# Products of constant tables on TensorE, where stages of an eight-core transformer trunk wait for data

## What was changed

A helper issues plain float32 products of the constant table with itself, 384 columns each, into a PSUM bank that the stage's own first use overwrites; nothing reads the results and no semaphore is added.

```diff
+def idle_products(net, pe, bank, n):
+
+    for _ in range(n):
+        pe.matmul(bank[:, 0:3 * P], const(net, "ident"), net.const[:, 0:3 * P], start=True, stop=True)
```

It is called on TensorE's stream in `in_a` (the only stage with both `norm` and `over`), `out1` and `down1` (`load`):

```diff
+                if norm and over:
+                    idle_products(net, pe, ps[1], 8)
+                elif load is not None:
+                    idle_products(net, pe, ps[1], 10)
                 if norm and not over:
                     roots_of_sums()
                 for b in range(NB):
...
                             if b == 0 and load is not None and not whole_f32:
                                 a_split(pe, K)
+                            if b == 0 and norm and over:
+                                idle_products(net, pe, ps[1], 3)
                             if b == 0 and norm:
                                 if whole_f32:
                                     pe.wait_ge(masked if n_mask else hf_s, K + 1)
```

in the two attention stages, `swa` and `na` alike:

```diff
+                idle_products(net, pe, ps_s[0], 12)
                 values(0, 0)
```

in `gla`:

```diff
+                idle_products(net, pe, ps_d[1], 8)
                 pe.wait_ge(z_in, 64)
...
+                idle_products(net, pe, ps_d[1], 4)
                 pe.wait_ge(z_min, 2 * PAIRS)
                 pe.wait_ge(z_abs, 2 * PAIRS)
                 pe.wait_ge(v_in, 16)
...
                 for d in range(2):
+                    if not d:
+                        idle_products(net, pe, ps_d[1], 8)
                     pe.wait_ge(ko_done, d + 1)
```

and in `body`:

```diff
+                idle_products(net, pe, ps[2], 12)
                 for t in range(S):
                     j, a, z = steps[t]
                     phase, b, segs = jobs[j]
```

## The computation

```python
for i in range(DEPTH):
    ...
    hl = modulate(rmsnorm(xl, g_mix_pre[i]), m_l[0], m_l[1])
    hc = modulate(rmsnorm(xc, g_mix_pre[i]), m_c[0], m_c[1])
    if i % 2 == 0:
        yc, yl = mixer_na_gla(hc, hl, w_in_ab[j], na_rpb[j], gla_wa2[j], gla_ba[j], gla_g[j], need_ctx)
    else:
        yc, yl = mixer_swa(hc, hl, w_in_c[j], swa_sink[j], cos, sin, need_ctx)
    xl = xl + m_l[2] * rmsnorm(yl @ w_out[i], g_mix_post[i])
    hl = modulate(rmsnorm(xl, g_ffn_pre[i]), m_l[3], m_l[4])
    xl = xl + m_l[5] * rmsnorm(conv_ffn(hl, w_up[i], conv_w[i], conv_b[i], w_down[i]), g_ffn_post[i])
    ...
return xl
```

## Where the time went without the edit

| | |
|---|---|
| time, three runs | 1700.01 us median (1699.53 to 1701.74) |
| profiled execution, slowest core (core 0) | span 1708.1 us; PE busy 1418.8 us (83%), DVE 774.7 (45%), ACT 585.2 (34%) |
| spans of the eight cores in it | 1679.2 to 1708.1 us; mean granted TensorE clock 0.889 to 0.912 |

### Profiler output for the unedited kernel

The page is one execution under the profiler, slowest core; times in us unless marked ns, Lnnn a source line. Parts: engine busy times, 40 slices in busy tenths (PEclk is TensorE's granted clock), DMA queues, the critical chain, the costliest instruction groups (busy, mean ns, idle before and its releaser), DMA issues. The chain is left out here.

```text
span 1708.1 us, 24826 instructions; the slowest of 8 cores (1679.2 to 1708.1 us)
## 1 busy us (share of the span) xinstructions
PE 1418.8 (83%) x9972; PEld 1268.8 (74%) x9972; DVE 774.7 (45%) x1450; ACT 585.2 (34%) x1074; POOL 300.4 (18%) x311
## 2 busy tenths in 40 slices
PE   3599969996788747866879999999998894867968
PEld 2388759885566525546779999999998894657968
DVE  3632362110445465664677444446336551643421
ACT  2421041110444354223444333334444441523310
POOL 0200040001120020311221111111333131411100
PEclk9687859998799858987879999999999997888989
DMA  9731113212994275748312222224545445716984
GB/s 275 219 116 69 55 50 130 93 59 88 311 296 136 69 238 148 225 146 234 124 62 87 85 85 84 84 85 132 171 156 132 139 153 146 182 45 181 314 267 148
DMA packets 107554, 248.49 MB, mean 145 GB/s; under 512 B 10608, under 2 KB 62224, under 8 KB 107312
## 3 DMA queue, kind: packets, MB, share of 16 engines
q1 hardware_dynamic: 80128, 193.89, 38.0%
q10 hardware_dynamic: 21840, 33.03, 6.7%
q0 software_dynamic: 5472, 19.99, 3.3%
HBM read 222.16 MB, written 24.72 MB: 145 GB/s over the span
## 5 line engine op out<-in xcount | busy, mean ns | idle before, releaser
L2538 PE MATMUL body_ps<-body_region,body_w_hi 128*128 128x388 f32 (+1 forms) x2496 | 530.3, 318 | 31.7 <-DVE body_region L2657 13.1
L2538 PEld LDWEIGHTS body_ps<-body_region,body_w_hi 128*128 128x128 f32 x2496 | 411.7, 194 | 37.3 <-DVE body_w_lo L2653 15.9
L2538 PE MATMUL body_ps<-body_region,body_w_lo 128*128 128x388 f32 (+1 forms) x1248 | 349.6, 317 | 0.0
L2538 PEld LDWEIGHTS body_ps<-body_region,body_w_lo 128*128 128x128 f32 x1248 | 221.9, 194 | 0.0
L2653 DVE TENSOR_TENSOR body_w_lo<-body_w_raw,body_w_hi 128x1024 fp32r<-128x1024 f32 (+1 forms) x124 | 150.8, 1218 | 108.2 <-ACT body_w_hi L2560 107.9
L2560 ACT ACTIVATE body_w_hi<-body_w_raw 128x1024 fp32r<-128x1024 f32 (+1 forms) x124 | 127.4, 1028 | 104.4 <-PE body_ps L2538 73.4
L2767 DVE SCALAR_TENSOR_TENSOR body_wide<-body_ps,pcol,body_wide 128x387 f32<-128x387 f32 (+1 forms) x176 | 87.1, 546 | 139.7 <-ACT body_wide L2633 139.1
L2633 ACT ACTIVATE body_wide<-body_ps,pcol 128x388 f32<-128x388 f32 (+1 forms) x88 | 50.5, 616 | 152.0 <-PE body_ps L2538 152.0
L886 PE MATMUL in_a_ps<-in_a_h_hi,in_a_w_hi 128*128 128x512 f32 (+1 forms) x328 | 83.0, 349 | 20.4 <-DVE in_a_w_lo L661 13.7
L886 PE MATMUL up_ps<-region,ring 128*128 128x130 f32 x704 | 81.9, 280 | 1.2 <-DVE region L695 1.2
L886 PEld LDWEIGHTS up_ps<-region,ring 128*128 128x128 f32 x704 | 81.7, 195 | 1.3 <-issue 1.3
(11 more groups left out here) (360 smaller groups left out, 2212.2 us busy)
## 6 DMA issues: line engine op xcount, KB each, us to landing
body_w_raw<-in_w_up SPq DMA_DIRECT2D x52, 512.0 KB, 3.8
ring<-in_w_up SPq DMA_DIRECT2D x44, 512.0 KB, 5.8
gla_w_mod<-in_w_mod ACTq DMA_DIRECT2D x14, 1536.0 KB, 9.7
body_w_raw<-in_w_dn SPq DMA_DIRECT2D x32, 512.0 KB, 3.8
ring<-in_w_dn SPq DMA_DIRECT2D x16, 704.0 KB, 6.7
na_w_mod<-in_w_mod ACTq DMA_DIRECT2D x7, 1536.0 KB, 19.0
na_bias<-in_na_bias SPq DMA_DIRECT2D x8, 1280.0 KB, 16.2
w_mod<-in_w_mod SPq DMA_DIRECT2D x6, 1536.0 KB, 22.0
```

The source lines that it names most:

```text
L2538: m = pe.matmul(at(j, s), wt[n % CUTS][:, w], h[s][:, K, :], start=(K == 0 and i == 0), stop=(K == kt - 1 and i == 2))
```

## Timing with the edit

Change in run time: +0.93%.

The kernel became slower. Its median is 1718.69 us beside 1701.74 us before, over five runs of each; the ratio is 1.0093, 95% interval 1.0067 to 1.0119.

A forecast was written before the change was run, and what follows sets the result against it. It took TensorE to wait for loads and other engines' splits, then run its first products at the lower clock. Gains of about 8 us, less 2 for products outlasting their wait, gave 1694 us, between 1686 and 1703.

The forecast's parts named there:

- the sum of gains and costs: Over the stages in_a, gla, out1, down1 and body: about 8 us gained, less 2 us for products outlasting their wait.
- The strongest way to the other side: In in_a's first block the clock stays low, seven tiles add 10 us, 1710 us; slower by over 0.2% had 0.14.
- The price of a product: One added product of 384 columns should take about 0.4 us at full clock and 0.75 at half.
- The row it was drawn from: Profile row read as eight plain products of 128 columns taking 1.25 us at a clock near 0.81.
- the clock rise after the second tile and 2.7 us saved: In in_a, three added products fill each tile's 2.8 us period, so the clock rises; 2.7 us saved.
- The 5.5 us at half clock behind the last tile: In in_a, the half-clock stretch after 243.95 us was to take half its time.
- 5.5 us of gains: Half-speed time given back: gla 2 us, out1 about 1.5, down1 1, body 1.
- 2 us for all products that run past their wait: Over all stages, a cost of 2 us taken off the gains for added products that outlast their wait.
- nothing predicted: In na and swa the added work ends long before the load lands and the clock drops again: no gain.

## Review

### Why the prediction was wrong

The prediction was 1694 us, faster. The kernel took 1718.69 us, 0.93% slower, and the time lies outside the range given.

**The main cause is a stage that the prediction did not count.** The text ahead of it said that `in_a` is the only stage with both `norm` and `over`; the first projection, `in_n`, has them too. So the change puts three products in front of each of `in_n`'s eight k tiles, and the sum of gains and costs had no term for them. Left out of the changed kernel, `in_n`'s products take the whole loss with them (1.0006 of the kernel before, interval 0.9986 to 1.0025, where the changed kernel on that chip was at 1.0070); put alone into the kernel before, they make 1.0062 of it, some 10.5 us (interval 1.0035 to 1.0089). The step that failed is the reading of which calls reach the helper, before any reading of a profile.

**The way it loses was named, at the wrong place.** The strongest way to the other side had tiles of `in_a` outgrow their period, for 10 us. That is what happened in `in_n`: its last k tile began 11.6 us later from the same first product. But it did not need the lower clock. `in_a`'s real products use some 70% of a 2.8 us period at half clock and 0.9 us at full, where 1.9 us of added ones just fill it. `in_n` has three products where `in_a` has two, and waited at most 0.6 us per tile at a granted clock of 0.81: 2.0 us of real and 2.4 us of added work make 4.34 us there, and at a clock of 1.00 the tile still grows to 3.67 us. With `in_n`'s eight products at the start kept and only those between the tiles left out, the time was that of the kernel before (1.0011, interval 0.9983 to 1.0039).

**The price of a product was too low.** The estimate was 0.4 us at full clock and 0.75 at half. From the start of one added product to the start of the next the trace after has 0.645 us at a granted clock of 1.00, 0.79 at 0.81 and 1.28 at 0.50. (Up to the start of the real product behind them three take only 1.64 us at 1.00, but that product's first record then lasts 0.3 us longer.) The row it was drawn from counts records, and a plain float32 product is two of them: the eight records that took 1.25 us were four products, so the estimate halved the price before it was scaled. A split product of 388 columns takes 0.177 us at full clock, per column 3.7 times less. The Trainium skill, "FP8 and Floating Point Precision", section "TensorE Precision Notes", says that true float32 is four passes through the array; the trace comes near to it with 3.7.

**`in_a`: the clock rose, the gain was eaten.** The prediction had the clock rise after the second tile and 2.7 us saved. The clock rose even ahead of the first real tile, and the tiles kept their 2.8 us. The 5.5 us at half clock behind the last tile are gone, and from its first real product to its last the stage is 2.2 us shorter. But the three products ahead of the first tile stand behind the wait for the weights, and the first real product starts 15.9 us after the stage before, in place of 13.8 (medians over the cores). The net is -0.5 us in the mean, not -2.7.

**`gla`, `out1`, `down1`, `body`: the gain came, the cost was higher.** The prediction counted 5.5 us of gains here and paid 2 us for all products that run past their wait. From the first real product to the last, `out1` is 2.2 us shorter, `down1` 2.5, `body` 3.2 and `gla` 4.0: 11.9 us. But the first real products of the four start 14.4 us later in sum. A stage's own instructions begin 4 to 10 us after the last product of the stage before, and ten products that begin at half clock take over 9 us, so they end after the load has landed (timeline of TensorE after, the starts of `gla`, `out1` and `down1`):

```profile
594.59 6.97 PE L179 MATMUL gla_ps_d<-const 128*128 128x384 f32 x16 [3.88 <-PEq L1520]
601.49 14.31 PE L1943 MATMUL gla_z<-gla_att,gla_o 16*128 16x512 f32 x24
...
1527.03 9.66 PE L179 MATMUL out_ps<-const 128*128 128x384 f32 x20 [5.69 <-PEq L1075]
1536.53 8.67 PE L898 MATMUL out_ps<-region,ring 128*128 128x130 f32 x76
...
1656.88 9.59 PE L179 MATMUL down_ps<-const 128*128 128x384 f32 x20 [10.26 <-PEq L501]
1666.31 3.96 PE L898 MATMUL down_ps<-region,ring 128*128 128x128 f32 x34
```

The real product now follows the added ones without a wait in all three: the added ones, not the load, end last. In the median of the cores `out1` starts 13.9 us after the last product of the stage before, in place of 10.2, and `down1` 17.6 in place of 13.6. Over all stages behind `in_n`, 17.8 us of shorter lengths stand against 18.0 us of later starts. This balance is read from two traces. With `in_n`'s products left out, leaving out those of `out1` and `down1` too made these two stages 4.6 us shorter in the trace, but moved the time by less than its uncertainty.

**`na` and `swa`: nothing predicted, almost nothing came, for another reason.** The prediction had the added products end long before the load lands. They begin 6 us into the wait and last 10 us, so in `na` the first real product follows at once, and in `swa` after 1.2 us. The net is -1.5 and +0.3 us. In these two stages the prediction was right by luck.

What stays open is the size: the whole change cost 0.70, 0.93 and 1.22% in three comparisons. How many cores sit at a granted clock of 0.81 in `in_n` differs between runs and chips (two, eight and two here), and it does not order these three by itself.

### What to carry to other kernels

Products issued to hold a clock are free only while they end before the wait they stand in; count a filler's price at the lower clock, from the moment the engine really enters the stage, and put none between a wait and the work it releases. Between tiles, compare filler plus real work at the clock that the stage gets with the tile's period: in `in_a` the two came out even at full clock, in `in_n` they were too long at either clock. Before pricing a change under a condition, list every call that meets the condition.

### What the runs showed of the hardware that was not expected

The granted clock has a level between the two, 0.81, and it goes by pairs of cores (stretch 100 to 110 us of the kernel before, core 0 and core 2, the same stage and the same full load):

```profile
100.00:110.00 10.00, 10.00 (x47) 8.66 (x47) 1.95 (x4) 1.06 (x1) 0.02 (x1) 0.81 0.12 46
...
100.00:110.00 10.00, 10.00 (x53) 8.47 (x52) 4.62 (x6) 1.06 (x1) 0.54 (x1) 1.00 0.22 88
```

The clock can fall while TensorE is busy. In `gla` it had risen behind the added products, and then it fell to 0.50 while the engine ran products of 16 rows by 512 columns from 601.49 us without a gap (stretches of the kernel after, core 2):

```profile
598.00:604.00 6.00, 6.00 (x19) 3.16 (x18) 0.00 (x0) 0.06 (x1) 0.49 (x5) 1.00 0.93 258
605.00:615.00 10.00, 10.00 (x15) 4.35 (x14) 4.65 (x3) 2.92 (x3) 0.00 (x0) 0.50 0.97 308
```

Core 0 shows the same, 9.97 us busy of these last 10 at 0.50. Why it fell is not shown.
